# Softmax units of four heads over two neighbouring PSUM banks

**Profiler page.** One profiled execution on the slowest core, in us unless ns is written; L12 is line 12 of the kernel. 1 busy time (PEld: TensorE's weight loads), 2 busy tenths in 40 slices (PEclk: granted clock), 3 DMA queues, 4 the chain that ended last, 5 costly groups with the idle time before them and its releaser, 6 DMA issues.

```text
span 2400.4 us, 42465 instructions; the slowest of 8 cores (2389.3 to 2400.4 us)
## 1 busy us (share of the span) xinstructions
PE 2332.6 (97%) x13592; PEld 1306.8 (54%) x13592; DVE 1389.4 (58%) x2817; ACT 764.4 (32%) x1739; POOL 763.0 (32%) x1062
## 2 busy tenths in 40 slices
PE   6999999999999999999999999999999999999997
PEld 3566666655555455466665666554454654544444
DVE  4633366866565884833347233757858478566335
ACT  4311255332155332411123111453324543233113
POOL 2200123563124563400123001325644156432111
PEclk9999999999999999999999999999999999999999
DMA  9544444444344554444444344445454454447453
GB/s 220 85 67 67 67 64 73 77 64 81 63 65 81 81 79 82 70 66 70 67 66 71 62 66 67 73 82 80 69 87 76 69 85 80 66 75 147 73 78 98
DMA packets 111575, 189.72 MB, mean 79 GB/s; under 512 B 44288, under 2 KB 78208, under 8 KB 110720
## 3 DMA queue, kind: packets, MB, share of 16 engines
q0 software_dynamic: 66640, 159.93, 42.6%
q1 hardware_dynamic: 44720, 27.08, 4.4%
HBM read 329.83 MB, written 8.39 MB: 141 GB/s over the span
## 4 chain that ended last, share of the span: by engine, by line
PE 87%; DMA 4%; POOL 3%; issue 2%; DVE 2%; ACT 1%; SPq 0%; DVEq 0%; POOLq 0%; ACTq 0%
PE PS L1100 48%; PE PS L1122 24%; PE PS L1150 5%; PE PS L1220 5%; DMA s_PTs<-s_Pm 3%; PE PS L1159 2%; DMA s_X<-xT 1%; PE PS L1174 1%; PE PS L1187 1%; POOL s_accb L1770 1%; ACT s_sqb L1302 1%; DVE s_smb L1600 0%; DMA s_FW<-wgu 0%; POOL s_Pm L1841 0%; POOL s_PTs L1850 0%
## 5 line engine op out<-in xcount | busy, mean ns | idle before, releaser
L1100 PE MATMUL PS<-s_H,s_FW 128*128 128x384 bf16 (+1 forms) x7040 | 1328.2, 348 | 4.0 <-DMA s_FW<-wgu 3.4
L1100 PEld LDWEIGHTS PS<-s_H,s_FW 128*128 128x128 bf16 x7040 | 687.5, 98 | 589.6 <-issue 9.0
L1122 PE MATMUL PS<-s_aT,s_FW 128*128 128x384 bf16 (+3 forms) x3600 | 669.5, 344 | 7.2 <-DVE s_aT L1484 3.6
L1484 DVE TENSOR_TENSOR s_aT<-s_stm,PS 128x384 bf16<-128x384 f32 (+1 forms) x440 | 266.3, 606 | 507.4 <-PE PS L1100 498.5
L1122 PEld LDWEIGHTS PS<-s_aT,s_FW 128*128 128x128 bf16 x3600 | 349.6, 98 | 294.3 <-issue 14.6
L1495 DVE SCALAR_TENSOR_TENSOR s_X<-PS,s_X 128x384 f32<-128x384 f32 (+3 forms) x656 | 388.3, 597 | 183.5 <-PE PS L1122 181.1
L1283 ACT ACTIVATE s_stm<-PS 128x384 f32<-128x384 f32 (+1 forms) x242 | 123.2, 510 | 705.0 <-PE PS L1100 704.5
L1716 POOL DMA_DIRECT2D s_FW<-wdn x128 | 93.6, 731 | 538.9 <-PE PS L1100 529.0
L1711 POOL DMA_DIRECT2D s_FW<-wgu x176 | 98.8, 562 | 483.1 <-PE PS L1122 289.4
L1302 ACT ACTIVATE s_sqb<-s_X 128x768 bf16<-128x768 f32 (+2 forms) x172 | 132.3, 789 | 243.4 <-DVE s_X L1495 116.2
L1285 ACT ACTIVATE s_stm<-PS 128x512 f32<-128x512 f32 (+1 forms) x198 | 111.2, 562 | 268.9 <-PE PS L1100 265.3
(11 more groups left out here) (83 smaller groups left out, 1412.1 us busy)
## 6 DMA issues: line engine op xcount, KB each, us to landing
s_FW<-wgu POOLq DMA_DIRECT2D x176, 512.0 KB, 5.4
s_FW<-wdn POOLq DMA_DIRECT2D x64, 384.0 KB, 4.9
s_FW<-wdn POOLq DMA_DIRECT2D x64, 320.0 KB, 4.5
s_MW<-win POOLq DMA_DIRECT2D x24, 512.0 KB, 5.7
s_MW<-wout POOLq DMA_DIRECT2D x16, 512.0 KB, 5.2
s_X<-xT SPq DMA_DIRECT2D x5, 1536.0 KB, 15.2
out<-s_X SPq DMA_DIRECT2D x6, 768.0 KB, 4.1
out<-s_X SPq DMA_DIRECT2D x6, 512.0 KB, 3.8
```

The lines of the kernel that those rows point to most:

```text
L1100: ins = e.matmul(fb(s)[:, 0:n], lhsT=FW[:, s.load.slot, o + k * 128:o + (k + 1) * 128], rhs=H[:, k, s.a0 * 128:s.a1 * 128], start=k == 0, ...
L1122: ins = e.matmul(fb(s)[:, 0:n], lhsT=FW[:, s.load.slot, w0 + j * 128:w0 + (j + 1) * 128], rhs=aT[:, j, l0:l0 + n], start=j == 0, stop=j == ...
L1484: e.tensor_tensor(out=aT[:, s.j, l0:l0 + n], in0=stm[:, s.slot, 0:n], in1=fb(s)[:, 0:n], op=ALU.mult).then_inc(hid_done.sem, hid_done.tick(s))
```

**Starting point.**

| what | value |
|---|---|
| median of 3 runs | 2399.66 us |
| profiled execution, its own time | 2401.91 us |
| its span on the slowest core | 2400.4 us |
| TensorE busy | 2332.6 us (97%) |
| VectorE busy | 1389.4 us (58%) |
| ScalarE busy | 764.4 us (32%) |
| GpSimd busy | 763.0 us (32%) |
| matmuls of the feed-forward, L1100 and L1122 | 1328.2 and 669.5 us |
| exponentials, L1423, 128x128 | 264 of 366 ns |
| normalisations, L1841, 128x256 | 132 of 612 ns |

**Task.**

```python
for l in range(2):
    x = x + 0.5 * swiglu(rms_norm(x, ffn1_norm[l]), ...)        # 1024 -> 2816 -> 1024
    z = rms_norm(x, mix_norm[l]) @ w_in[l]                      # 1536 columns
    # 8 query heads, 2 key/value heads of 64, blocks of 128 queries, window of 128 keys
    s = where(band, q @ k.T * scale, -inf)                      # 128 queries x 256 keys
    m = maximum(max(s), sink)
    p = exp(s - m)
    y_attn = (p / (sum(p) + exp(sink - m))) @ v
    y = concat([y_attn, spatial_gating(z), pooling(z)])
    x = x + y @ w_out[l]
    x = x + 0.5 * swiglu(rms_norm(x, ffn2_norm[l]), ...)
out = rms_norm(x, final_norm)
```

**Modification.** A unit has four heads and takes two neighbouring banks at once (`wide`). The rings are resized: normalised probabilities 2 to 1 buffers of twice the size, transposed ones 8 to 4, small vectors 4 to 2. The planner asks for a free aligned pair of banks for a unit, and places single-bank users by preference beside a bank that is in use. Each instruction of the chain on VectorE and GpSimd, and the transposing DMA, works on twice the columns; the exponential is one instruction for each head as before.

```diff
-NFRONT = 6
-FILLS = 2
+NFRONT = 3
+FILLS = 4
...
+    def take(self, owner, wide=False):
+        return Hold(self, owner, wide)
+    def spots(self, wide):
+        out = []
+        n = len(self.held)
+        for i in range(0, n, 2 if wide else 1):
+            both = self.held[i:i + 2] if wide else self.held[i:i + 1]
+            if all(c is None or c.left == 0 for c in both):
+                out.append((max([0.0] + [max(x.fin for x in c.ops) for c in both if c is not None]), i))
+        return sorted(out)
...
-        self.eb, self.pm, self.pts, self.smb, self.tgb = Ring(2), Ring(2), Ring(8), Ring(4), Ring(3)
+        self.eb, self.pm, self.pts, self.smb, self.tgb = Ring(2), Ring(1), Ring(4), Ring(2), Ring(3)
...
+    def score(self, m, b, gi):
+
+        s = Step("score", b=b, gi=gi, mix=m)
+        m.unit[b, gi] = s
         ti = tile_at(m.tiles, b)
-        bank, e, pm, pt, sm = self.mbank.take(s), self.eb.take(s), self.pm.take(s), self.pts.take(s), self.smb.take(s)
+        bank = self.mbank.take(s, wide=True)
+        e, pm, pt, sm = self.eb.take(s), self.pm.take(s), self.pts.take(s), self.smb.take(s)
...
-        o = self.op("pe", "score", s, t_mm(256, 2), [m.qc[2 * gi, ti].op, m.qc[2 * gi + 1, ti].op, m.copy and m.copy.op] + ks, [bank])
-        o = self.op("dve", "s_hide", s, t_dve(256), [o, self.masks], [bank])
+        o = self.op("pe", "score", s, t_mm(256, 4), [m.qc[2 * gi, ti].op, m.qc[2 * gi + 1, ti].op, m.copy and m.copy.op] + ks, [bank])
+        o = self.op("dve", "s_hide", s, t_dve(512), [o, self.masks], [bank])
         if b == OWNB:
-            o = self.op("dve", "s_edge", s, t_dve(256), [o], [bank])
-        o = self.op("dve", "s_top", s, t_dve(256), [o], [bank, sm])
+            o = self.op("dve", "s_edge", s, t_dve(512), [o], [bank])
+        o = self.op("dve", "s_top", s, t_dve(512), [o], [bank, sm])
         o = self.op("dve", "s_min", s, 0.1, [o, self.sink], [sm])
         o = self.op("dve", "s_sink", s, 0.1, [o], [sm])
-        o = self.op("act", "exp", s, 2 * (t_act(128, 1) + 0.1) + 0.25, [o], [bank, e, sm], table="exp")
+        o = self.op("act", "exp", s, 4 * (t_act(128, 1) + 0.1) + 0.25, [o], [bank, e, sm], table="exp")
         r = self.op("dve", "s_total", s, 0.1, [o], [sm])
         r = self.op("dve", "s_over", s, 0.18, [r], [sm])
-        o = self.op("pool", "pnorm", s, t_pool(256), [o, r], [e, sm, pm])
+        o = self.op("pool", "pnorm", s, t_pool(512), [o, r], [e, sm, pm])
         o = self.op("sp", "xpose", s, 0.8, [o], [pm, pt], xpose=True)
-        s.op = self.op("pool", "mask", s, 2 * t_pool(256), [o, self.masks], [pt], lag=2.5)
+        s.op = self.op("pool", "mask", s, 2 * t_pool(512), [o, self.masks], [pt], lag=2.5)
...
-                spots = [(0.0 if c is None else max(x.fin for x in c.ops), i) for i, c in enumerate(h.ring.held) if c is None or c.left == 0]
-                h.place = min(spots)[1]
+                spots = h.ring.spots(h.wide)
+                if h.ring is self.mbank and not h.wide:
+                    spots = sorted((max(t, best), not h.ring.partner_busy(i), i) for t, i in spots)
+                h.place = spots[0][-1]
                 h.old = h.ring.held[h.place]
                 h.ring.held[h.place] = h
+                if h.wide:
+                    h.old2 = h.ring.held[h.place + 1]
+                    h.ring.held[h.place + 1] = h
                 h.ring.given += 1
...
-        Eb = sb("Eb", [128, 2, 2, 256], F32)
-        Pm = sb("Pm", [128, 2, 256], BF16)
-        PTs = sb("PTs", [128, 8, 4, 128], BF16)
+        Eb = sb("Eb", [128, 2, 512], F32)
+        Pm = sb("Pm", [128, 1, 4, 128], BF16)
+        PTs = sb("PTs", [128, 4, 2, 4, 128], BF16)
...
-                for i in range(2):
-                    ins = e.matmul(gb(s)[:, i * 256:(i + 1) * 256], lhsT=QT[:, 2 * s.gi + i, q0:q0 + 128],
-                                   rhs=KP[:, s.ty, k0:k0 + 256], start=True, stop=True)
+                for ty in range(2):
+                    for i in range(2):
+                        ins = e.matmul(PS[:, 4 + s.bank + ty, i * 256:(i + 1) * 256], lhsT=QT[:, 2 * s.gi + i, q0:q0 + 128],
+                                       rhs=KP[:, ty, k0:k0 + 256], start=True, stop=True)
...
-                q.wait_ge(p_masked, s.prevs[1])
                 for ty in range(2):
                     for kb in range(2):
                         ins = e.matmul(gb(s)[:, s.gi * 256:(s.gi + 1) * 256], lhsT=VP[:, s.b - m.base - 1 + kb, ty, :],
-                                       rhs=PTs[:, s.prevs[ty].slots[2], 2 * kb:2 * kb + 2, :].rearrange("p i q -> p (i q)"),
+                                       rhs=PTs[:, s.prevs[0].slots[2], kb, 2 * ty:2 * ty + 2, :].rearrange("p i q -> p (i q)"),
...
-                for i in range(2):
-                    e.activation(out=Eb[:, ie, i, 0:128], in_=half(s, 1)[:, i, :], func=AF.Exp,
-                                 bias=sv[:, 2 + i:3 + i], scale=1.0, accum_out=sv[:, 6 + i:7 + i])
-                e.activation(out=sv[:, 8:10], in_=sv[:, 4:6], func=AF.Exp).then_inc(exp_done.sem, exp_done.tick(s))
+                for i in range(4):
+                    e.activation(out=Eb[:, ie, i * 128:(i + 1) * 128], in_=half(s, 1)[:, i, :], func=AF.Exp,
+                                 bias=sv[:, 4 + i:5 + i], scale=1.0, accum_out=sv[:, 12 + i:13 + i])
+                e.activation(out=sv[:, 16:20], in_=sv[:, 8:12], func=AF.Exp).then_inc(exp_done.sem, exp_done.tick(s))
 
...
-                e.tensor_reduce(out=smb[:, s.slot2, 0:2], in_=half(s, 1), axis=AX.X, op=ALU.max, negate=True).then_inc(
+                e.tensor_reduce(out=smb[:, s.slot2, 0:4], in_=half(s, 1), axis=AX.X, op=ALU.max, negate=True).then_inc(
...
-                e.tensor_tensor(out=Pm[:, ip, :].rearrange("p (i j) -> p i j", i=2), in0=Eb[:, ie, :, 0:128],
-                                in1=sv[:, 12:14].unsqueeze(2).broadcast_to([128, 2, 128]), op=ALU.mult).then_inc(
+                e.tensor_tensor(out=Pm[:, ip, :, :], in0=Eb[:, ie, :].rearrange("p (i j) -> p i j", i=4),
+                                in1=sv[:, 24:28].unsqueeze(2).broadcast_to([128, 4, 128]), op=ALU.mult).then_inc(
...
-                e.tensor_tensor(out=PTs[:, it, 0:2, :], in0=PTs[:, it, 2:4, :], in1=wide(256), op=ALU.mult)
-                e.tensor_tensor(out=PTs[:, it, 2:4, :], in0=PTs[:, it, 2:4, :], in1=wide(384), op=ALU.mult).then_inc(
+                e.tensor_tensor(out=PTs[:, it, 0, :, :], in0=PTs[:, it, 1, :, :], in1=wide(256), op=ALU.mult)
+                e.tensor_tensor(out=PTs[:, it, 1, :, :], in0=PTs[:, it, 1, :, :], in1=wide(384), op=ALU.mult).then_inc(
...
-                e.dma_start_transpose(out=PTs[:, it, 2:4, :], in_=Pm[:, ip, :]).then_inc(
+                e.dma_start_transpose(out=PTs[:, it, 1, :, :], in_=Pm[:, ip, :, :].rearrange("p i j -> p (i j)")).then_inc(
```

More of the change, by code:

```diff
@@ L108 @@
     prev: typing.Any = None
+    prev2: typing.Any = None
     prevs: tuple = ()
@@ L186, in __init__, with partner_busy @@
         self.given = 0
-    def take(self, owner):
-        return Hold(self, owner)
+    def take(self, owner, wide=False):
[8 more added lines that the diff above has]
+        return sorted(out)
+    def partner_busy(self, i):
+        c = self.held[i ^ 1] if i ^ 1 < len(self.held) else None
+        return c is not None and c.left > 0
 class Hold:
-    def __init__(self, ring, owner):
-        self.ring, self.owner = ring, owner
+    def __init__(self, ring, owner, wide):
+        self.ring, self.owner, self.wide = ring, owner, wide
         self.ops = []
@@ L200, in __init__ @@
         self.old = None
+        self.old2 = None
         self.turn = -1
@@ L541, in p_tile @@
             s.op = self.op("act", "pout", bd, t_act(no, 1), [s.bd_op], [bank])
-    def score(self, m, b, gi, ty):
-        s = Step("score", b=b, gi=gi, ty=ty, mix=m)
-        m.unit[b, gi, ty] = s
+    def score(self, m, b, gi):
+        s = Step("score", b=b, gi=gi, mix=m)
+        m.unit[b, gi] = s
         ti = tile_at(m.tiles, b)
-        bank, e, pm, pt, sm = self.mbank.take(s), self.eb.take(s), self.pm.take(s), self.pts.take(s), self.smb.take(s)
+        bank = self.mbank.take(s, wide=True)
+        e, pm, pt, sm = self.eb.take(s), self.pm.take(s), self.pts.take(s), self.smb.take(s)
@@ L563, in score, with pv @@
         return s
-    def pv(self, m, b, gi, units, bank):
-        s = Step("pv", b=b, gi=gi, mix=m, prevs=tuple(units))
+    def pv(self, m, b, gi, unit, bank):
+        s = Step("pv", b=b, gi=gi, mix=m, prevs=(unit,))
         m.pv[b, gi] = s
@@ L571, in pv @@
         vs = [m.vc[i].op for i in (b - 1, b) if i in m.vc]
-        s.op = self.op("pe", "pv", s, t_mm(256, 4), [u.op for u in units] + vs, [u.prevs[4] for u in units] + [bank], lag=0.5)
+        s.op = self.op("pe", "pv", s, t_mm(256, 4), [unit.op] + vs, [unit.prevs[4], bank], lag=0.5)
         if gi == 0:
@@ L607, in mixer @@
             m.copy = Step("kvcopy", mix=m)
```

(48 more changed lines are left out.)

**Effect.** New time over old: 0.9978, so close to no change.

The kernel with units of four heads takes 2395.0 us in the median of 21 runs. Against the kernel before on the same chips the ratio is 0.9978, 95% interval 0.997 to 0.9985: faster by 0.22%, some 5 us of 2400 (0.0022 x 2400 = 5.3). The ratios compare undisturbed executions only; in the others of either kernel the cores of one die have a lower clock. The profiled execution took 2393.22 us, with a span of 2391.7 us on its slowest core.

What follows compares the result with a forecast made beforehand. The prediction took TensorE to bound the kernel. At most 14.8 us off 2399.7 gives about 2385; a few microseconds of extra chain against a few saved made 2402 us likeliest, between 2386 and 2428.

Steps and rivals of the forecast that it cites:

- the limit of 14.8 us for the softmax waits: TensorE's softmax waits, all four stages: 8.2 us for banks, 6.6 us for masked probabilities; the most the change can return.
- VectorE's 56 us of saved busy time: Softmax sums and maxima: small VectorE instructions halve, but VectorE is not the limit, so most of that buys nothing.
- the term for a longer chain: Softmax chain: 1 us or less extra per four-head unit, 66 units, mostly covered by feed-forward matmuls; a few microseconds in all.
- the single staging buffer: Normalised probabilities have one buffer, not two, and GpSimd already waits 57.4 us for transposes to free it; adds chain latency.
- The two neighbouring banks: A unit needs two neighbouring free banks of four, so its scores mostly wait for the last unit's exponentials; adds chain latency.
- A second step: TensorE's work stays as it is: the same score and value matmuls in half as many, larger groups.

**Why the prediction was wrong.**

**The main cause.** The kernel became 0.22% faster because the planner laid another order, one that fits the durations of its large instructions and in which TensorE waits less; that the coarser units are cheaper by themselves, in whatever order, is not borne out. TensorE's named waits in the mixing stages fell from 23.1 to 18.7 us in the mean of the cores. With every instruction of the kernel before left as it was, and only the planner's estimates of five operations set to their measured durations, the ratio was 0.9969; with the value products asked for three pairs of units behind their scores in place of two 0.9957; with 0.3 us more assumed for the transposes 0.9976. All three are at the change's 0.9978 or below it. The changed kernel with those same three changes of order took 1.0002, 1.0028 and 0.9976. Over four orders each, the small units average 0.9976 and the large ones 0.9996. The order of the kernel before was the worst of the four that were tried with its units. That the kernel got faster and not slower was thus, as far as these orders show, luck of the order.

**What held.** TensorE bounds the kernel, and its work stays: 2332.6 us busy before, 2332.1 after. The time that can come back is TensorE's idle time in the mixing stages, and the limit of 14.8 us for the softmax waits was right: on the profiled cores 8.2 + 6.6 us became 3.3 + 0, so 11.5 us came back. VectorE's 56 us of saved busy time did not show as such. The range, 2386 to 2428 us, holds the time.

**What failed.** The forecast was a few microseconds slower, 2402 us, and the time went the other way by about 5. The step that failed is the term for a longer chain: 1 us or less of extra chain for each of 66 units of four heads, mostly covered, but more in all than the few microseconds saved. The chain got no longer. From a unit's scores to its last masking it took 17.1 us, where the two units before took 20.2 us from the first's scores and 18.5 us from the second's. The prediction read the single staging buffer as a longer wait and counted nothing for half as many transposes. A transpose of twice the columns took 1.18 us on its queue where the small one took 1.15, it landed no later (2.9 us against 3.3), and GpSimd's wait for a free buffer fell from 57.4 to 19.2 us. With the transposes alone split in two again that wait went to 48.6 us and the ratio to 0.9998. The two neighbouring banks did not lengthen the wait of the scores either: 3.3 us in place of 8.2.

**What was left out.** A second step failed: the sum took the order of TensorE's work as given. It is not: durations and rings enter the planner, and every engine's order is laid anew. That brought costs that no row of the softmax could show, the down projections' waits for hidden values from 3.6 to 9.4 us on the profiled cores, of which 2.1 us stand behind the exponentials of four heads. In the mean of the cores the softmax waits gave back 13.2 - 3.4 = 9.8 us, and all other waits took (18.7 - 3.4) - (23.1 - 13.2) = 5.4 us of it again. It also means that the sign of a change this small could not be read from the page: order changes that touch nothing else moved the ratio between 0.9957 and 1.0028.

**Why splitting undoes the gain.** In the order laid for large instructions, splitting the chain's instructions again, all or either half of them, gave 1.0007, 0.9998 and 0.9995. That could be taken as proof for the coarser instructions. Read with the re-laid orders of the small units, it says less: an order is good for the durations it was laid for, and the split chain took 17.5 to 18.3 us where unsplit it took 17.1. The pieces also had to wait for each other, which the units of two heads do not. With the transposes alone split the named waits grew by 0.5 us only, so where that run lost its 5 us stays open. What makes one order fit better than another is not settled either; the planner's estimates as measured helped the small units and not the large ones.

**What to carry to other kernels.**

Where a program lays a fixed order from estimated durations, a change of a few tenths of a per cent is not to be credited to its idea until the same idea has been seen in more than one order: nudge an estimate or a distance in both kernels, and compare the means. When the bounding engine is 97% busy, list its waits by releaser before and after: here the sum of the list moved by 4.4 us while the time moved by 5, and what one wait gives back another can take. It is a guide and no more: in other runs of these kernels the two differed by up to 4 us. Here three edits of constants in the planner gave the kernel before 0.24 to 0.43%, the change 0.22%.

**What the runs showed of the hardware.**

A transposing DMA between two on-chip buffers cost the same for 128x512 as for 128x256: 1176 against 1154 ns on the queue, 2.9 against 3.3 us to landing in the median. Merging two into one about halves the pair's time on the queue.

VectorE's operations on a few columns cost the same for four columns as for two: the median of the minimum against the sink is 164 ns for 128x4 and 160 ns for 128x2. The 128x512 maximum took 684 ns where two of 128x256 take 2 x 415 = 830. The Trainium skill, "VectorE: DVE Perf Modes", section "Rules for kernel authors", says to lower the number of operations rather than the semaphores between them; these durations agree for VectorE's own time, but the 56 us saved there were not what set the kernel's time.

The Trainium skill, "Perfetto Trace Analysis", section "Optimizing Scalar/DVE Operations", says that breaking up instructions may let work be completed sooner where VectorE and ScalarE have room and yet cause gaps on another engine. VectorE and ScalarE have that room here, 56% and 31% busy, and TensorE waits for them; with their instructions and GpSimd's broken up in the order of the changed kernel the ratio was 0.9995 where it had been 0.9978. That is no test of the sentence, since each stage still waited for both pieces and no work could be completed sooner.
